# Samples' step sizes and decays: copied to partitions by one matmul and a mask, in place of 128 spreading matmuls

### Which function is being tuned?

```python
def ssd_recurrent(x, dt, a, bm, cm, s0):          # heads h, channels p, state n
    ...
    s = s * jnp.exp(dtt * ar)[..., None, None] + jnp.einsum('bgrp,bgn->bgrpn', xt * dtt[..., None], bt)
    yt = jnp.einsum('bgrpn,bgn->bgrp', s, ct)
```

### What does the change do?

The transposes, the 128 matmuls and ScalarE's copies of the spread rows go. One float32 matmul with a 0/1 matrix (`copies`, built once) copies each sample's 64 numbers to its eight partitions, ScalarE moves the result to SBUF, and VectorE multiplies it with a 0/1 mask (`eighth`, built once) and sums over the eight groups of heads, which leaves each partition its own four step sizes and four decays (`factors`). GpSimd now orders raw x, B and C in four copies, TensorE turns them in one round, and ScalarE scales x by dt as it moves it out of PSUM. The z jobs wait for the copy of the 64 numbers.

```diff
--- before.py
+++ after.py
@@ -229,17 +229,19 @@
         sqb = [sq_b[:, 512 * b:512 * (b + 1)] for b in range(2)]
         e_all = sq16[:].rearrange("p q a b -> p (q a b)")[:, 0:256].rearrange("p (c h) -> p c h", c=8)
         cd_all = tsb[:].rearrange("p a b -> p (a b)").rearrange("p (c h) -> p c h", c=8)
-        dAT = sb("dAT", [32, 2, 16], F32)
+        copies = sb("copies", [16, 128], F32)
+        eighth = sb("eighth", [128, 8], F32)
+        dt64 = sb("dt64", [128, 64], F32)
         ysn = sb("ysn", [128, 32, 16], BF16)
         haloT = ysn[:, 0:16, :]
-        dec2 = sb("dec2", [128, 4], F32)
+        factors = sb("factors", [128, 2, 4], F32)
         rs16 = sb("rs16", [128, 2, 16], F32)
         smp_f = sb("smp_f", [128, 2048], F32)
         xin = [gi[:, 4096 + 4096 * b:8192 + 4096 * b].bitcast(F32) for b in range(2)] + [Sf, smp_f]
         BtokP = smp_f[:].bitcast(BF16).rearrange("p (c n) -> p c n", c=8)
         xddP = [post[4 + b][:, 0:1024] for b in range(2)]
         sxp = smp_f[:, 0:384].rearrange("p (a b) -> p a b", a=24)
-        decx, dtx, xdts, ysT = [smp_f[:, 384 + 256 * i:640 + 256 * i].rearrange("p (a b) -> p a b", a=16) for i in range(4)]
+        _, _, xdts, ysT = [smp_f[:, 384 + 256 * i:640 + 256 * i].rearrange("p (a b) -> p a b", a=16) for i in range(4)]
         yg_s = smp_f[:, 1408:1920].rearrange("p (q a b) -> p q a b", q=2, a=16)
         sumT = [sq_b[:].rearrange("p (c l) -> p c l", c=8), smp_f[:, 1408:1920].bitcast(BF16).rearrange("p (c l) -> p c l", c=8)]
         seg_lhs = [wdt[:].rearrange("p k c -> p (k c)").rearrange("p (q s) -> p q s", q=4),
@@ -516,7 +518,7 @@
         Z_PARTS.update({(i, part): 1 for i in range(8) for part in range(6) if i < 5 or part in ((0, 1, 2, 4) if i < 7 else (0, 1, 2))})
 
         def z_steps_pe(e):
-            e.wait_ge(*act_smp.at("spread", 1))
+            e.wait_ge(*act_smp.at("dt64"))
             for n in range(OF_JOB[JZ][0], OF_JOB[JS][0]):
                 for _ in proj_steps_pe(e, n):
                     yield
@@ -981,32 +983,15 @@
             e.dma_start(out=ssm_fin.rearrange("(j p) n -> p j n", p=128), in_=stgf.rearrange("p (j n) -> p j n", j=16)).then_inc(*d_fin.dma())
 
 
-        def spread_pe(e, part):
-            if part == 0:
-                e.wait_ge(*act_smp.at("da"))
-                e.wait_ge(*act_buf.at(len(BUFS) - 1))
-                for q in range(2):
-                    ins = e.transpose(out=bank(7)[0:32, 16 * q:16 * (q + 1)], in_=dtS[:, 1 - q, :], identity=identf[0:16, 0:16])
-                ins.then_inc(*pe_smp("dat"))
-                return
-            e.wait_ge(*act_smp.at("dat"))
-            for q in range(2):
-                pv = bank(7)[:, 256 * q:256 * q + 256].rearrange("p (j b) -> p j b", j=16)
-                for j in range(16):
-                    for hp in range(2):
-                        h = 2 * j + hp
-                        ins = e.matmul(pv[64 * hp:64 * hp + 64, j, :], lhsT=identf[0:32, h:h + 1].to_broadcast([32, 64]),
-                                       rhs=dAT[:, q, :], start=True, stop=True)
-            ins.then_inc(*pe_smp("spread"))
-
-        def spread_act(e, part):
-            if part == 0:
-                e.wait_ge(*pe_smp.at("dat"))
-                e.copy(out=dAT[:].rearrange("h q b -> h (q b)"), in_=bank(7)[0:32, 0:32]).then_inc(*act_smp("dat"))
-                return
-            e.wait_ge(*pe_smp.at("spread"))
-            for q in range(2):
-                e.copy(out=(decx if q == 0 else dtx), in_=bank(7)[:, 256 * q:256 * q + 256].rearrange("p (j b) -> p j b", j=16)).then_inc(*act_smp("spread", q))
+        def spread_pe(e):
+            e.wait_ge(*act_smp.at("da"))
+            e.wait_ge(*dve_init.at("copies"))
+            e.wait_ge(*act_buf.at(len(BUFS) - 1))
+            e.matmul(bank(7)[:, 0:64], lhsT=copies[:], rhs=dtS[:].rearrange("b q h -> b (q h)"), start=True, stop=True).then_inc(*pe_smp("dt64"))
+
+        def spread_act(e):
+            e.wait_ge(*pe_smp.at("dt64"))
+            e.copy(out=dt64[:], in_=bank(7)[:, 0:64]).then_inc(*act_smp("dt64"))
 
         def octets(rows, t):
 
@@ -1019,37 +1004,30 @@
         ordered = Sb[:].bitcast(F32).rearrange("p (q c) -> p q c", q=8)
 
         def order_smp_pool(e):
-            e.wait_ge(*dve_smp.at("xdt"))
+            e.wait_ge(*act_conv.at("ssilu", 0))
+            e.wait_ge(*act_conv.at("ssilu", 1))
             e.wait_ge(*pe_ssd.at("off", 7, 3))
-            for q in range(6):
+            for q in range(4):
                 if q:
                     e.wait_ge(*pool_smp.at(q - 1))
-                if q < 4:
-                    e.tensor_copy(out=ordered[:, q, :].rearrange("p (b u) -> p b u", u=8), in_=octets(decx if q < 2 else xdts, q % 2)).then_inc(*pool_smp(q))
+                if q < 2:
+                    e.tensor_copy(out=ordered[:, q, :].rearrange("p (b u) -> p b u", u=8), in_=octets(sxp[:, 0:16, :], q)).then_inc(*pool_smp(q))
                 else:
-                    e.tensor_copy(out=ordered[:, q, :].rearrange("p (b g v) -> p b g v", g=4, v=2), in_=pairs(sxp[:, 4 * q:4 * q + 4, :])).then_inc(*pool_smp(q))
-
-        def turn_smp_pe(e, part):
+                    e.tensor_copy(out=ordered[:, q, :].rearrange("p (b g v) -> p b g v", g=4, v=2), in_=pairs(sxp[:, 8 + 4 * q:12 + 4 * q, :])).then_inc(*pool_smp(q))
+
+        def turn_smp_pe(e):
             e.wait_ge(*act_ssd.at("fin", 3))
-            if part == 0:
-                e.wait_ge(*pool_smp.at(3))
-                for q in range(4):
-                    ins = e.transpose(out=bank(7)[:, 128 * q:128 * (q + 1)], in_=ordered[:, q, :], identity=identf)
-            else:
-                e.wait_ge(*act_smp.at("x2"))
-                e.wait_ge(*pool_smp.at(5))
-                for q in range(2):
-                    ins = e.transpose(out=bank(7)[:, 128 * q:128 * (q + 1)], in_=ordered[:, 4 + q, :], identity=identf)
-            ins.then_inc(*pe_smp("turned", part))
-
-        def turn_smp_act(e, part):
-            e.wait_ge(*pe_smp.at("turned", part))
-            if part == 0:
-                for t in range(2):
-                    e.copy(out=dec2[:, 2 * t:2 * t + 2], in_=bank(7)[:, 128 * t:128 * (t + 1)].rearrange("p (h q) -> p h q", h=2)[:, :, 0])
-                e.copy(out=x2, in_=bank(7)[:, 256:512]).then_inc(*act_smp("x2"))
-            else:
-                e.copy(out=bc2, in_=bank(7)[:, 0:256]).then_inc(*act_smp("bc2"))
+            e.wait_ge(*pool_smp.at(3))
+            for q in range(4):
+                ins = e.transpose(out=bank(7)[:, 128 * q:128 * (q + 1)], in_=ordered[:, q, :], identity=identf)
+            ins.then_inc(*pe_smp("turned"))
+
+        def turn_smp_act(e):
+            e.wait_ge(*pe_smp.at("turned"))
+            e.wait_ge(*dve_smp.at("factors"))
+            for h in range(4):
+                e.activation(out=x2[:, 64 * h:64 * h + 64], in_=bank(7)[:, 64 * h:64 * h + 64], func=AF.Copy, scale=factors[:, 0, h:h + 1])
+            e.copy(out=bc2, in_=bank(7)[:, 256:512]).then_inc(*act_smp("bc2"))
 
         def yback_pe(e):
             e.wait_ge(*dve_smp.at("dot", 31))
@@ -1059,9 +1037,14 @@
             ins.then_inc(*pe_smp("yback"))
 
         def smp_prep_dve(e):
-            e.wait_ge(*act_smp.at("spread", 1))
-            e.wait_ge(*act_conv.at("ssilu", 1))
-            e.tensor_tensor(out=xdts, in0=sxp[:, 0:16, :], in1=dtx, op=ALU.mult).then_inc(*dve_smp("xdt"))
+
+            e.wait_ge(*act_smp.at("dt64"))
+            e.wait_ge(*dve_init.at("eighth"))
+            prod = ysT.rearrange("p a b -> p (a b)")[:, 0:64]
+            e.tensor_tensor(out=prod.rearrange("p (q u h) -> p q u h", q=2, u=8), in0=dt64[:].rearrange("p (q u h) -> p q u h", q=2, u=8),
+                            in1=eighth[:].unsqueeze(1).unsqueeze(3).to_broadcast([128, 2, 8, 4]), op=ALU.mult).then_inc(*dve_smp("own"))
+            e.wait_ge(*dve_smp.at("own"))
+            e.tensor_reduce(out=factors[:], in_=prod.rearrange("p (q u h) -> p q h u", q=2, u=8), axis=AX.X, op=ALU.add).then_inc(*dve_smp("factors"))
 
         def smp_load_sp(e, s):
             k = s % 2
@@ -1105,7 +1088,7 @@
                 prod = outer[m % 2]
                 e.wait_ge(*d_state_in[k].at(s))
                 e.wait_ge(*act_smp.at("outer", m, 7))
-                e.scalar_tensor_tensor(out=rows, in0=rows, scalar=dec2[:, s // 4:s // 4 + 1], in1=prod.rearrange("p r n -> p (r n)"),
+                e.scalar_tensor_tensor(out=rows, in0=rows, scalar=factors[:, 1, s // 4:s // 4 + 1], in1=prod.rearrange("p r n -> p (r n)"),
                                        op0=ALU.mult, op1=ALU.add).then_inc(*dve_smp("state", m))
                 yield
                 e.wait_ge(*dve_smp.at("state", m))
@@ -1652,8 +1635,8 @@
                     sums_pe(e, (j - 28) // 2)
                 if 35 <= j < 39:
                     buffers_pe(e, j - 35)
-                if j >= 41 and j < 43:
-                    spread_pe(e, j - 41)
+                if j == 41:
+                    spread_pe(e)
```

(14 more changed lines are left out.)

### What does the profiler show before the change?

How to read it: one execution, slowest core, us unless ns; L and a number is a source line. 1 busy time by engine, 2 the same in 40 slices (tenths; PEclk the granted TensorE clock), 3 DMA queues, 4 the chain that set the end, 5 groups by cost and what they waited for, 6 DMA issues and landing times.

```text
span 1312.8 us, 23583 instructions; the slowest of 8 cores (1306.1 to 1312.8 us)
## 1 busy us (share of the span) xinstructions
PE 1260.9 (96%) x8596; PEld 757.0 (58%) x8596; DVE 805.7 (61%) x1110; ACT 602.5 (46%) x1120; POOL 251.1 (19%) x253
## 2 busy tenths in 40 slices
PE   4899999999999999898999999999999999999996
PEld 2455556666666666555666666666666654444443
DVE  5478887557567787867377985556555458321225
ACT  5488775557554667664454344443333210000312
POOL 0100000000003536352564211211111100000020
PEclk9899999999999999988999999999999999999998
DMA  8975545334222322207457667788887649533345
GB/s 236 187 164 129 129 97 107 65 66 72 42 35 46 51 48 50 49 1 166 76 129 149 141 171 186 160 178 159 187 191 167 138 94 257 107 65 65 64 113 212
DMA packets 35991, 155.84 MB, mean 119 GB/s; under 512 B 3869, under 2 KB 9157, under 8 KB 26949
## 3 DMA queue, kind: packets, MB, share of 16 engines
q0 software_dynamic: 20816, 82.39, 38.6%
q1 hardware_dynamic: 14250, 71.56, 16.2%
q10 hardware_dynamic: 812, 0.38, 0.1%
HBM read 209.97 MB, written 27.25 MB: 181 GB/s over the span
## 4 chain that ended last, share of the span: by engine, by line
PE 92%; DVE 3%; issue 2%; ACT 2%; DMA 1%; DVEq 0%; SPq 0%; ACTq 0%
PE ps L507 66%; PE ps L1473 17%; PE ps L755 1%; PE ps L347 1%; PE ps L795 1%; PE ps L784 1%; ACT s_gi L306 1%; PE ps L845 1%; PE ps L632 1%; DMA s_gi<-xs 1%; PE ps L1448 1%; PE ps L371 1%; PE ps L655 1%; PE ps L766 1%; PE ps L780 0%
## 5 line engine op out<-in xcount | busy, mean ns | idle before, releaser
L507 PE MATMUL ps<-s_big,s_Wp 128*128 128x347 bf16 (+2 forms) x4992 | 757.0, 313 | 0.3 <-DVE s_big L1297 0.2
L507 PEld LDWEIGHTS ps<-s_big,s_Wp 128*128 128x128 bf16 x4992 | 486.1, 98 | 261.9 <-issue 2.8
L575 DVE SCALAR_TENSOR_TENSOR s_big<-s_big,s_cvec 128x1040 f32<-128x1040 f32 (+1 forms) x132 | 174.4, 1321 | 39.7 <-ACT s_big L549 30.0
L485 POOL DMA_DIRECT2D s_Wp<-w_cols x124 | 67.2, 544 | 655.6 <-PE ps L507 617.6
L507 PE MATMUL ps<-s_post,s_Wp 128*128 128x512 bf16 x640 | 145.4, 386 | 3.3 <-DVE s_post L334 2.6
L1473 PE MATMUL ps<-s_Wp,s_post 128*128 128x512 bf16 x512 | 112.2, 379 | 1.0 <-ACT s_big L1313 1.0
L1473 PE MATMUL ps<-s_Wp,s_gi 128*128 128x512 bf16 x512 | 111.9, 379 | 0.0
L507 PEld LDWEIGHTS ps<-s_post,s_Wp 128*128 128x128 bf16 x640 | 62.6, 99 | 77.7 <-issue 9.2
L1092 ACT ACTIVATE s_Sf<-s_smp_f 128x128 f32<-128x128 f32 x256 | 87.1, 391 | 25.2 <-DVE s_smp_f L1116 20.4
L1256 DVE TENSOR_TENSOR s_big<-ps,s_big 128x347 f32<-128x347 f32 (+1 forms) x48 | 24.9, 518 | 104.4 <-PE ps L507 104.4
L1473 PEld LDWEIGHTS ps<-s_Wp,s_post 128*128 128x128 bf16 x512 | 49.7, 98 | 62.4 <-issue 3.6
(11 more groups left out here) (277 smaller groups left out, 1336.4 us busy)
## 6 DMA issues: line engine op xcount, KB each, us to landing
s_Wp<-w_cols POOLq DMA_DIRECT2D x124, 512.0 KB, 6.7
s_post<-sssm SPq DMA_DIRECT2D x16, 1024.0 KB, 8.4
ssm_smp<-s_post SPq DMA_DIRECT2D x16, 1024.0 KB, 6.0
s_Wp<-w_out POOLq DMA_DIRECT2D x7, 2048.0 KB, 15.6
s_gi<-xs SPq DMA_DIRECT2D x12, 1024.0 KB, 9.6
s_big<-xs SPq DMA_DIRECT2D x5, 1024.0 KB, 24.8
y_own<-s_big SPq DMA_DIRECT2D x5, 1024.0 KB, 3.9
s_Sf<-xs SPq DMA_DIRECT2D x3, 1024.0 KB, 10.8
```

Source lines behind the costliest of these rows:

```text
L485: e.dma_start(out=Wp[:, 2048 * s:2048 * (s + 1)], in_=w_cols[col_tile(col)]).then_inc(*d_w[s].dma(j))
L507: ins = e.matmul(bank(bk)[:, 0:c1 - c0], lhsT=Wslot[s][:, kt, :], rhs=src[:, kt, c0:c1], start=(kt == 0), stop=(kt == 15))
L575: e.scalar_tensor_tensor(out=acc[rb][:, lo:hi], in0=raw[rb][:, i + lo:i + hi], scalar=cw(i, ct), in1=acc[rb][:, lo:hi], op0=ALU.mult, op1= ...
```

### How fast was the old version?

| | us |
|---|---|
| median of 3 runs | 1313.35 (1312.91 to 1314.83) |
| the profiled execution's own time | 1314.31 |
| its span, slowest core (all: 1306.1 to 1312.8) | 1312.8 |
| TensorE matmuls busy | 1260.9 (96%) |
| VectorE busy | 805.7 (61%) |
| ScalarE busy | 602.5 (46%) |
| GpSimd busy | 251.1 (19%) |
| share of TensorE in the chain that ended last | 92% |

### What did the forecast say?

TensorE was taken to set the time around the change and to do most of the rest. The sum 3.84 + 0.14 - 0.15 + 1.7 + 0.2 = 5.7 us, nearly all expected at the end, gave 1307.6 us, range 1305.5 to 1310.3.

### What happened to the run time?

Faster: a run takes 0.63% less time than it did.

| | before | changed |
|---|---|---|
| first timing, us | 1312.91, 1313.35, 1314.37, 1314.83 | 1305.52, 1305.79 |
| ratio, 95% interval | | 0.9937 [0.9921, 0.9953] |
| timed again with the experiments, median us | 1312.98 (13 runs) | 1306.08 (3 runs) |
| ratio, 95% interval | | 0.9946 [0.9926, 0.9965] |

The changed kernel is faster by 0.5 to 0.6%, 7 to 8 us.

A forecast was written before the change was run, and what follows sets the result against it.

The forecast's parts named there:

- The stretch itself: TensorE's 128 float32 spreading matmuls in the 3.9 us from 390.1: the chain runs through them for 3.84 us, to be saved.
- 1.7 us more: Projection behind the small matmuls: 4.2 us at granted clock 0.59 would be about 2.5 us at full clock, returning 1.7 us.
- VectorE's new pair: Replaces a 3.24 us multiply beside GpSimd's 3.62 us operation: first half waits as long, second adds 0.3 us against idle time.
- the idle time that the pair was priced against: VectorE's 1.57 us of idle time before its next operation but one, set against the 0.3 us the second half adds.
- The fear that the reduction would be held by the next GpSimd operation: TensorE starves in the first scan chunk, clock falls there and later, ending about 1314.5 us; slower by over 0.2%: chance 0.03.
- The one matmul in place of the spreading: One matmul with 64 moving columns replaces the spreading matmuls and the two transposes ahead; should take about 0.15 us.
- the two transposes: Ahead of the spreading matmuls on TensorE; the chain runs through them for 0.14 us, counted as saved.
- The single round of turning the samples' rows: In the order step four transposes stay where six stood, saving another 0.2 us.
- the scan as only moved forward: Evictions, convolution and first scan steps are released by TensorE and should move forward with it; no separate gain in the sum.

### Why was the prediction right in size and direction, and where it missed?

The forecast was 1307.6 us in a range of 1305.5 to 1310.3; the time was 1305.5 to 1306.7, at the lower end of the range. The main cause of the gain is the stretch of narrow float32 matmuls that TensorE no longer runs between the last two convolution jobs, with the low clock that it brings. With that stretch alone put back, as unused work and with every other part of the change in place, the kernel took 1312.96 us, level with the kernel before at 1312.98; without it, timed together with these two, 1306.08 us. Taken out of the kernel before alone, with two wide float32 matmuls of 1.12 us in its place, it gave 3.7 us, 4.6 without the 0.9 us that those two cost. So two thirds or more of the 6.9 us are the stretch; up to 2.3 us came only with the rest of the change, about half of it in the scan and right behind it, where the kernel with the two wide matmuls had low clock on more cores.

The stretch itself was put at 3.84 us of TensorE's time, and 1.7 us more were expected from the granted clock, which stood at 0.59 in the 4.2 us behind it. The two projection jobs around it went from 19.8 to 14.2 us: 5.6 us against 3.84 + 1.7 = 5.54. That the clock falls because of the narrow matmuls was argued from the rows of before, and the runs bear it out: 3.8 us of wide matmuls in the same place left the clock at 1.00 and cost 3.7 us (17.9 us for the two jobs), and the old amount of narrow ones brought 19.8 us back. What about them does it, their 16 columns, their float32 passes or their 32 of 128 rows, no run separates. The low clock is the lower of the engine's two levels, 1.2 against 2.4 GHz, for part of those 4.2 us. The Trainium skill, page "TensorE: Matmul & The Clock Gate", section "What's actually happening", says that the clock has these two levels and that the lower one is the default, from which activity releases it; the mix at 0.59 agrees with two levels.

VectorE's new pair, a product and a reduction in place of a multiply of x by dt, was expected to cost nothing, and did so. Its product took 3.04 us while GpSimd's operation of 3.62 us ran, its reduction 0.27 us, and TensorE (core 1) waited in the first scan chunk for 1.5 + 0.2 us as before, for an operation ahead of the pair, and for nothing right behind it. But the idle time that the pair was priced against, 1.57 us, was a wait for TensorE at low clock and is gone with it; what hides the pair is a wait of VectorE for ScalarE, 1.50 us, which the prediction didn't name, so that step held in part by luck. The Trainium skill, page "SBUF — State Buffer", section "SBUF: two separate sides", says that VectorE and GpSimd share a pair of ports as an exclusive lock, which a VectorE operation with two SBUF inputs waits for while a GpSimd operation that reads SBUF has it; the trace agrees, with 3.04 us for 64 elements a partition, begun 0.66 us behind GpSimd's operation and ended 0.08 us behind it. The fear that the reduction would be held by the next GpSimd operation didn't come true: on core 1 it ran in the 0.55 us between two of them, from 420.55 to 420.82 us, with the next from 420.92.

Three steps missed. The one matmul in place of the spreading was put at 0.15 us; it took 0.36 us, in two passes (two records of the trace), so that replacing the two transposes (0.14 us) cost 0.2 us where the sum had a wash. The single round of turning the samples' rows, in place of two, was to save 0.2 us behind the scan; the mean of the two jobs there is 15.35 us before and 15.32 to 15.39 after. On 10 of 14 cores 0.1 to 0.2 us of it did arrive (15.2 us), but on the other four the low clock at the scan's end reaches further into these jobs (15.7 us) and takes it back. And the sum took the scan as only moved forward: it became 1.2 to 1.4 us shorter, for a reason that the prediction didn't have. At the first scan chunk TensorE waits 1.7 us for VectorE in both kernels. Before, the clock fell there on all 8 cores and the z-gate projection job around it took 14.2 us; in the changed kernel 12.5 us where it doesn't fall, which is on 10 of 16 cores, or about 1.0 us in the mean; with the old stretch put back the clock fell on all 8 again, and the scan was 0.3 us shorter than before. So the direct gain was 5.6 - 0.2 = 5.4 us, the scan brought 1.2 to 1.4 us, and the span of the mean core fell by 6.8 to 7.0 us. That the sum came out near the time is partly luck: a saving of 0.2 us that didn't arrive in the mean and a matmul priced 0.2 us too low were outweighed by a gain in the scan that the sum didn't have. The second timing of the same kernels, 6.9 us apart, fits that; the 8 us of the first timing, on two runs, is more than the stages show.

The stretch bears on the clock in the scan more than 25 us after it: with it 24 of 24 cores showed the low clock there, over all traces, and without it 16 of 40. The same wait of TensorE, 1.5 to 1.7 us, is there in all of them. The traces point to the moment of that wait. On every core of them the clock passes between its two levels only at evenly spaced moments. Counted from the last of these, the wait began 0.2 to 2.1 us later on all 40 cores where the clock fell (0.7 to 1.8 us on the 24 with the stretch), and outside that range on all 24 where it stayed. So the stretch seems to act there through the time by which it moves the wait; no run moved or shortened the wait alone, so that stays open.

### What carries over to other kernels?

Many narrow matmuls in one stretch can cost more than their own rows show, here 1.7 us beside 3.84: look at the granted clock of the wide ones behind them, and again at the next place where TensorE waits. One matmul that copies rows to the partitions that need them, with a mask to pick from the copies, replaced 64 that fed a few columns each, and the gain was in the main TensorE's time with its clock, not the shorter chain behind it. Steps that lay beside TensorE's stream (a round of turning, copies, a VectorE pair) moved the end by nothing measurable as long as the stretch stood, so price the stream first.

### What did the runs show of the hardware that was not expected?

The clock fell while TensorE was busy all the time by the profile. Behind 3.9 us of 128 narrow passes it stood at 0.59 to 0.61 for about 4 us, and in a stretch of twice the length it fell inside the stretch (0.79 over 9.3 us). One core of the kernel before had no low clock behind the stretch, and took 18.1 us for the two jobs where the others took 19.8 to 21.4; with the old stretch put back in the changed kernel one core did the same, at 18.1 us.

The same narrow passes cost 30 ns each in a closed stretch at full clock (3.9 us for 128) and 55 ns each in groups of eight between wide bf16 matmuls (14.0 us for 256), with no low clock. Spreading them thin saved the clock and lost more than that: by these rows 3.2 us more for 128 passes, against 1.7 us.

A float32 matmul stands as two records in these traces (one in the program is x2, 64 are x128), and its smallest forms are not free: 0.36 us for 64 moving columns, 1.12 us for two of 256.
